# Output, query and memory-output rows by tokens, one more weight buffer, transposes in place of fold products

**Profile.** One profiled execution on the slowest core, in us unless ns is written; L12 is line 12 of the kernel. 1 busy time (PEld: TensorE's weight loads), 2 busy tenths in 40 slices (PEclk: granted clock), 3 DMA queues, 4 the chain that ended last, 5 costly groups with the idle time before them and its releaser, 6 DMA issues.

```text
span 575.5 us, 7151 instructions; the slowest of 8 cores (572.7 to 575.5 us)
## 1 busy us (share of the span) xinstructions
PE 564.1 (98%) x3074; PEld 408.9 (71%) x3074; DVE 256.7 (45%) x330; ACT 173.7 (30%) x229; POOL 82.7 (14%) x53
## 2 busy tenths in 40 slices
PE   8999999999999999999999999999999999999995
PEld 7887888888888888888888888737767447553331
DVE  3845655454453454354353353784872432031100
ACT  5734421221322321322313311672244231220011
POOL 0000699950000000000000000003650000000000
PEclk9999999999999999999999999999999999999999
DMA  8998322322221331232122231499648999999994
GB/s 235 280 327 293 119 95 73 121 99 74 106 114 73 93 127 74 81 140 73 65 82 74 75 145 73 147 288 347 244 147 269 303 338 342 346 342 346 332 338 151
DMA packets 18048, 106.29 MB, mean 185 GB/s; under 512 B 1889, under 2 KB 3297, under 8 KB 6114
## 3 DMA queue, kind: packets, MB, share of 16 engines
q1 hardware_dynamic: 18016, 105.84, 54.0%
q10 hardware_dynamic: 2, 0.00, 0.0%
HBM read 105.58 MB, written 0.26 MB: 184 GB/s over the span
## 4 chain that ended last, share of the span: by engine, by line
PE 90%; DMA 7%; DVE 1%; ACT 1%; SPq 0%; issue 0%
PE bank L1289 22%; PE bank L1291 22%; PE bank L1290 22%; DMA w_raw<-in_weights 7%; PE bank L1684 5%; PE bank L1297 5%; PE bank L1513 3%; PE bank L1303 3%; PE bank L1334 3%; PE bank L1661 1%; PE bank L1640 1%; PE bank L1398 1%; PE bank L1439 1%; PE bank L1698 0%; PE bank L1369 0%; PE bank L1358 0%
## 5 line engine op out<-in xcount | busy, mean ns | idle before, releaser
L1289 PE MATMUL bank<-n_hi,w_hi 128*128 128x512 f32 x352 | 138.6, 394 | 0.6 <-DVE up L915 0.6
L1290 PE MATMUL bank<-n_lo,w_hi 128*128 128x512 f32 x352 | 137.2, 390 | 0.0
L1291 PE MATMUL bank<-n_hi,w_lo 128*128 128x512 f32 x352 | 137.1, 390 | 0.0
L524 ACT ACTIVATE w_hi<-w_raw 128x2048 fp32r<-128x2048 f32 (+1 forms) x36 | 67.2, 1867 | 126.5 <-PE bank L1291 123.9
L872 DVE TENSOR_TENSOR w_lo<-w_raw,w_hi 128x2048 fp32r<-128x2048 f32 (+1 forms) x36 | 82.5, 2292 | 43.9 <-ACT w_hi L524 43.9
L1289 PEld LDWEIGHTS bank<-n_hi,w_hi 128*128 128x128 f32 x352 | 66.1, 188 | 15.9 <-issue 2.3
L1290 PEld LDWEIGHTS bank<-n_lo,w_hi 128*128 128x128 f32 x352 | 66.1, 188 | 14.0 <-issue 0.5
L1291 PEld LDWEIGHTS bank<-n_hi,w_lo 128*128 128x128 f32 x352 | 66.1, 188 | 13.7
L1289 PE MATMUL bank<-h_hi,w_hi 128*128 128x512 f32 x176 | 68.5, 389 | 0.0
L1290 PE MATMUL bank<-h_lo,w_hi 128*128 128x512 f32 x176 | 68.5, 389 | 0.0
L1291 PE MATMUL bank<-h_hi,w_lo 128*128 128x512 f32 x176 | 68.5, 389 | 0.0
(11 more groups left out here) (227 smaller groups left out, 572.0 us busy)
## 6 DMA issues: line engine op xcount, KB each, us to landing
w_raw<-in_weights SPq DMA_DIRECT2D x93, 1024.0 KB, 17.0
hT<-in_xT SPq DMA_DIRECT2D x8, 256.0 KB, 7.7
w_raw<-in_weights SPq DMA_DIRECT2D x8, 256.0 KB, 7.9
memT_raw<-in_memT SPq DMA_DIRECT2D x1, 1024.0 KB, 23.4
w_raw<-in_weights SPq DMA_DIRECT2D x2, 512.0 KB, 4.3
mem_raw<-in_mem SPq DMA_DIRECT2D x1, 1024.0 KB, 10.9
const<-in_constants SPq DMA_DIRECT2D x1, 352.5 KB, 13.6
u_rows<-in_final_gain SPq DMA_DIRECT2D x1, 256.0 KB, 11.9
```

Source lines behind the costliest of these rows:

```text
L524: act.activation(w_hi[HI_SLOT[n]][:, 0:w], w_raw[RAW_SLOT[n]][:, 0:w], ACT.Copy).then_inc(w_hi_act, 1)
L1289: pe.matmul(dst, w[0], x[0], start=first, stop=False)
L1290: pe.matmul(dst, w[0], x[1], start=False, stop=False)
L1291: return pe.matmul(dst, w[1], x[0], start=False, stop=last)
```

**Starting point.**

| what | us |
|---|---|
| time, median of 3 (lowest, highest) | 578.82 (578.37, 579.31) |
| the profiled execution: its own time | 577.75 |
| the profiled execution: span of its slowest core | 575.5 |
| spans of the 8 cores | 572.7 to 575.5 |
| TensorE busy | 564.1 (98% of the span) |
| VectorE busy | 256.7 (45%) |
| ScalarE busy | 173.7 (30%) |
| GpSimd busy | 82.7 (14%) |
| chain of waits: share of TensorE, of DMA | 90%, 7% |

**Task.**

```python
def memory_cross_attention(h, mem_n, w_xq, w_xkv, w_xo):
    bsz, seq, _ = h.shape
    m = mem_n.shape[1]
    q = (h @ w_xq).reshape(bsz, seq, X_HEADS, X_HEAD_DIM)
    k, v = jnp.split(mem_n @ w_xkv, 2, axis=-1)
    ...
    s = jnp.einsum("bshd,bmhd->bhsm", q, k).astype(jnp.float32) * (X_HEAD_DIM ** -0.5)
    p = jax.nn.softmax(s, axis=-1).astype(v.dtype)
    o = jnp.einsum("bhsm,bmhd->bshd", p, v).reshape(bsz, seq, D_MODEL)
    return o @ w_xo
...
    for l in range(DEPTH):
        h = h + 0.5 * swiglu_ffn(rms_norm(h, ffn1_norm[l]), ffn1_w_gu[l], ffn1_w_down[l])
        h = h + hybrid_mixer(rms_norm(h, mix_norm[l]), cos, sin, w_in[l], conv_w[l], conv_b[l],
                             conv_ln_g[l], conv_ln_b[l], lambda_q1[l], lambda_k1[l],
                             lambda_q2[l], lambda_k2[l], da_norm_g[l], w_out[l], l)
        h = h + memory_cross_attention(rms_norm(h, xattn_norm[l]), rms_norm(mem, mem_norm[l]),
                                       w_xq[l], w_xkv[l], w_xo[l])
        h = h + 0.5 * swiglu_ffn(rms_norm(h, ffn2_norm[l]), ffn2_w_gu[l], ffn2_w_down[l])
    return rms_norm(h, final_norm)
```

**Patch.** Five things are changed. (1) In `out`, `xq` and `xo` a weight tile is ordered so that each chunk of the contraction is multiplied with 256 columns into each half of the array; both halves hold finished sums, the copy to `rows` is 256 wide, and `turn_rows` (two transposes) takes the place of `fold_rows`. The query's norm is applied per token in that copy. (2) `RAW_BUFFERS` has one more buffer from the first key tile to the last `xk` tile, in memory that the queries' parts used, loaded once the queries are set; `o_r`, `squares`, two of the `taps_x` and others move. (3) Queries and conv windows are turned by transposes. (4) The positions are loaded to all 128 partitions by one DMA, and the matmul that spread them is gone. (5) The waits ahead of the `xv` tiles are one engine's each, the residual is reordered to the new layout, and ScalarE issues the store of its half of the output.

```diff
+RAW_BUFFERS += [(AT["k", 0] + 0.5, AT["xk", 3])]
...
-        squares = at("squares", E + 6 * KB, [P, DC, OWN])
-        o_r, xp = at("o_r", E + 8 * KB, [P, HEADS, OWN]), at("xp", E + 8 * KB, [P, 2, M])
+        o_r, xp = at("o_r", E, [P, HEADS, OWN]), at("xp", E + 8 * KB, [P, 2, M])
...
-        taps_at = [E + 8 * KB, E, E + 4 * KB]
+        taps_at = [squares_at, top[0] + 4 * KB + 4 * KB, E]
...
-        raw_at += [0, 16 * KB, 24 * KB, H, H + 8 * KB, norms_at, aT_at, TR + 8 * KB, ring, TR, 8 * KB, H + 16 * KB, TR]
+        raw_at += [0, 16 * KB, 24 * KB, H, H + 8 * KB, norms_at, aT_at, TR + 8 * KB, ring, TR, 8 * KB, H + 16 * KB, E + 4 * KB, TR]
...
+                elif s == SLOTS + 15:
+
+                    sp.wait_ge(q_set, 2)
...
+                    on_all = bass.AP(positions.tensor, positions.offset, [(0, P), (1, T)])
+                    sp.dma_start(pos_i[:, :], on_all).then_inc(pos_landed, 16)
...
-                w = M if kind == "xv" else T
-                act.activation(rows[:, 0, 0:w], bank[:, rows_bank((kind, b)), 0:w], ACT.Copy).then_inc(rows_act, 1)
+                w = T if kind == "xk" else M
+                if kind == "xq":
+                    act.wait_ge(token_r, 1)
+                act.activation(rows[:, 0, 0:w], bank[:, rows_bank((kind, b)), 0:w], ACT.Copy,
+                               scale=r_token if kind == "xq" else 1.0).then_inc(rows_act, 1)
...
-                dve.scalar_tensor_tensor(out=h_own[:, c0:c0 + 4, :], in0=folded_out(unit), scalar=factor,
-                                         in1=h_own[:, c0:c0 + 4, :], op0=ALU.mult, op1=ALU.add).then_inc(own_added, 1)
+                dve.tensor_tensor(by_half(h_own, b), turned_rows(*unit), by_half(h_own, b), ALU.add).then_inc(own_added, 1)
...
-            def fold_rows(kind, b):
-                rows_copied(kind, b)
-                for c in range(4):
-                    last = in_halves(bank[:, fold_bank((kind, b)), c * OWN:(c + 1) * OWN],
-                                     rows[:, UNIT[kind, b] % 2, c * P:(c + 1) * P], fold_1)
-                last.then_inc(folded, 1)
...
-                    last = own_product(bank[:, rows_bank(unit), :], c, x[:, c, :], own_cols(n, k * 4 * P, 4 * P), DC)
+                    for a in range(2):
+                        last = pe.matmul(bank[own_half(a), rows_bank(unit), 0:M], x[:, c, :], own_cols(n, (2 * k + a) * M, M),
+                                         start=c == 0, stop=c == DC - 1)
...
-                        last = in_halves(bank[:, 0, c0:c0 + OWN], t[0:OWN, h * P:(h + 1) * P], ident[0:OWN, 0:OWN])
+                        last = pe.transpose(bank[:, 0, c0:c0 + OWN], t[0:OWN, h * P:(h + 1) * P], ident[0:OWN, 0:OWN])
...
-                    last = in_halves(bank[:, 1, c * CW:(c + 1) * CW], u_rows[0:CONV_ROWS, c * P:(c + 1) * P],
-                                     ident[0:CONV_ROWS, CONV_ROWS - CW:CONV_ROWS])
+                    last = pe.transpose(bank[:, 1, c * CONV_ROWS:(c + 1) * CONV_ROWS], u_rows[0:CONV_ROWS, c * P:(c + 1) * P],
+                                        ident[0:CONV_ROWS, 0:CONV_ROWS])
...
-                        pe.matmul(bank[:, 5, :], ones[0:1, :], pos_f[:, :], start=True, stop=True).then_inc(pos_lam_spread, 1)
...
-                    if i % 2 == 0:
-                        pe.wait_ge(mixed_act, i // 2 + 1)
-                        pe.wait_ge(mixed_dve, i // 2 + 1)
+                    pe.wait_ge((mixed_act, mixed_dve)[i % 2], i // 2 + 1)
```

More of the change, by code:

```diff
@@ L258, in more @@
             return t
+        squares_at = top[0]
         ss, sq = more("ss", [P, T]), more("sq", [P, T])
@@ L283, in hybrid_layer @@
         fold = at("fold", top[0], [P, HEADS, OWN])
-        pos_i = at("pos_i", top[0], [1, T], I32)
+        pos_i = at("pos_i", top[0], [P, T], I32)
         conv_g, u_rows = more("conv_g", [P, T]), more("u_rows", [P, T])
-        pos_f, y_gain = u_rows[0:1, :], u_rows
+        pos_f, y_gain = u_rows, u_rows
+        squares = at("squares", top[0], [P, DC, OWN])
         u_win = more("u_win", [P, CC, CW])
@@ L290, in hybrid_layer @@
         sq_parts = more("sq_parts", [P, 2, OWN])
-        own_r, ln_r = more("own_r", [P, OWN]), more("ln_r", [P, OWN])
+        ln_r = more("ln_r", [P, OWN])
         fold_signed = more("fold_signed", [P, 2, OWN])
@@ L391, in gain, with by_half @@
             return over(par[:, g + c0:g + c0 + n], n)
-        def folded_out(unit):
-            return bank[:, fold_bank(unit), 0:4 * OWN].rearrange("p (c q) -> p c q", c=4)
         def turned_rows(kind, b):
-            n = {"xk": 4, "xv": 2}[kind]
+            n = 4 if kind == "xk" else 2
             return bank[:, fold_bank((kind, b)), 0:n * P].rearrange("p (j a q) -> p a j q", j=n, a=2)
+        def by_half(t, b):
+            return t[:, 4 * b:4 * b + 4, :].rearrange("p (a j) q -> p a j q", a=2)
         def query_columns(h):
@@ L477, in load @@
                     sp.wait_ge(pv_done, 1)
-                elif s in (SLOTS + 10, SLOTS + 15):
+                elif s == SLOTS + 15:
+                    sp.wait_ge(q_set, 2)
+                elif s in (SLOTS + 10, SLOTS + 16):
                     sp.wait_ge(own_n_done, DC)
@@ L513, in _ @@
                     sp.dma_start(y_gain[:, :], final_gain).then_inc(y_gain_landed, 16)
-            for to, done in ((0, y_act), (T // 2, y_dve)):
-                sp.wait_ge(done, 1)
-                sp.dma_start(out[:, to:to + T // 2], y[:, to:to + T // 2]).then_inc(y_stored, 16)
+            sp.wait_ge(y_dve, 1)
+            sp.dma_start(out[:, T // 2:T], y[:, T // 2:T]).then_inc(y_stored, 16)
             sp.wait_ge(y_stored, 32)
@@ L602, in own_root @@
                 act.wait_ge(own_stat, phase + 1)
-                act.activation((own_r[:, :], r_token)[phase], bank[:, 0, 0:(OWN, 1)[phase]], ACT.Sqrt, bias=eps,
-                               scale=1.0 / D).then_inc(own_std, 1)
+                act.activation(r_token, bank[:, 0, 0:1], ACT.Sqrt, bias=eps, scale=1.0 / D).then_inc(own_std, 1)
             def memory_squares(t):
@@ L628, in xo_copy @@
                 act.wait_ge(folded, UNIT["xv", b] + 1)
-                act.activation(op_b[:, 4 * b:4 * b + 4, :].rearrange("p (a j) q -> p a j q", a=2), turned_rows("xv", b),
-                               ACT.Copy).then_inc(xo_copied, 1)
+                act.activation(by_half(op_b, b), turned_rows("xv", b), ACT.Copy).then_inc(xo_copied, 1)
             def gate_silu(u, n):
                 if u == 0:
-                    act.wait_ge(token_r, 1)
+                    act.wait_ge(token_r, 2)
                 else:
@@ L654, in after @@
                     if i == GROUP - 1:
-                        act.wait_ge(pos_lam_spread, 2)
+                        act.wait_ge(pos_lam_spread, 1)
                         act.activation(lam_exp, bank[:, 4, 0:2], ACT.Exp).then_inc(lam_exped, 1)
@@ L687, in after @@
                     act.wait_ge(u_turned, 1)
-                    act.activation(u_win[:, :, :], bank[:, 1, 0:CC * CW].rearrange("p (c t) -> p c t", c=CC),
-                                   ACT.Copy).then_inc(u_copied, 1)
+                    windows = bank[:, 1, 0:CC * CONV_ROWS].rearrange("p (c t) -> p c t", c=CC)
+                    act.activation(u_win[:, :, :], windows[:, :, CONV_ROWS - CW:CONV_ROWS], ACT.Copy).then_inc(u_copied, 1)
                     act.activation(table_in, eps, ACT.Exp)
@@ L792, in after @@
                     act.activation(y_r, bank[:, 0, 0:1], ACT.Sqrt, bias=eps, scale=1.0 / D).then_inc(own_std, 1)
-                    act.wait_ge(token_r, 2)
+                    act.wait_ge(token_r, 3)
                     act.wait_ge(y_gain_done, 1)
                     act.activation(y[:, 0:T // 2], y_gained[:, 0:T // 2], ACT.Copy, scale=y_r).then_inc(y_act, 1)
+                    act.wait_ge(y_act, 1)
+                    act.dma_start(out[:, 0:T // 2], y[:, 0:T // 2]).then_inc(y_stored, 16)
             act.wait_ge(consts_set, 2)
             act.activation(table_in, eps, ACT.Copy)
-            act.dma_start(pos_i[:, :], positions).then_inc(pos_landed, 16)
             act.wait_ge(par_landed, 16)
@@ L859, in _ @@
                 taps = bass.AP(tap.tensor, tap.offset, [tap.ap[0], (0, OWN // 2), (CC, TAPS)])
-                if m == 1:
+                if m == 2:
                     pool.wait_ge(q_set, 2)
@@ L980, in copy_rows, with add_own @@
                     dve.wait_ge(folded, u - 1)
[L981 to L985, removed]
+                w = T if kind == "xk" else M
+                if kind == "xq":
+                    dve.wait_ge(token_r, 1)
+                    dve.tensor_scalar(rows[:, 1, 0:w], bank[:, rows_bank((kind, b)), 0:w], r_token, None,
+                                      ALU.mult).then_inc(rows_dve, 1)
+                else:
+                    dve.tensor_copy(rows[:, 1, 0:w], bank[:, rows_bank((kind, b)), 0:w]).then_inc(rows_dve, 1)
+            def add_own(phase, b):
+                unit = (("out", "xo")[phase], b)
```

(51 more changed lines are left out.)

**Estimate beforehand.** The prediction took the weight stream to bound the end: 3.1 + 0.9 + 0.7 = 4.7 us earlier, about half a microsecond lost, so 4.3 us less. It forecast 574.5 us, range 572.6 to 577.3 us.

**Outcome.** Change in run time: -0.96%.

The changed kernel takes 573.36 us (median of five) beside 578.82 us before: a ratio of 0.9904, 95% interval 0.9889 to 0.9920, or 5.5 us less. The prediction was 574.5 us. The profiled execution took 572.75 us; its spans by core are 568.1 to 570.7 us.

What follows compares the result with a forecast made beforehand.

Steps and rivals of the forecast that it cites:

- The end is set by the weight stream: Near the kernel's end: TensorE waits three times for weights, 2.5 us together, while DMA is 98% busy from 446 us.
- The extra buffer falls into the trough from 417 to 446 us: Where DMA is only 64% busy at 207 GB/s: one more tile loads there, taking 3.1 us from the saturated stretch.
- The stream ends 4.7 us earlier: 3.1 us for the tile, 1.6 us for TensorE's earlier releases: End of the weight loads: 3.1 us from one tile, 0.9 us from the positions, 0.7 us from queries and conv windows.
- The stream stays the limit: At the kernel's end: TensorE gains 5.6 us, the weight loads 4.7 us, so the loads still set the end.
- Row turns: In the out, query and memory-output tiles: two transposes replace the fold, 0.25 us saved in each of six, 1.5 us.
- half-width passes are neutral: In the same tiles: 256-column passes cost as much as 512-column ones, 0.45 us per 1,024 columns in both.
- The positions product: Ahead of the trough: its two passes of 1.1 us busy go, about 0.9 us in sequence.
- Queries and windows turned by transposes: Ahead of the trough: three times the difference between sixteen 64-column passes and two transposes, 0.69 against 0.44 us, so 0.7 us.
- half a microsecond that was to be lost: In the weight loads: about half a microsecond lost where the extra tile is not a full tile of lead.
- On TensorE's side: Whole kernel: 2.5 us of waits, 1.6 us of earlier work and 1.5 us in six row turns, 5.6 us.
- The forecast for the other side: Twelve output, query and memory-output tiles each lose 0.3 us to doubled weight loads, no lead gained: 581.5 us; slower 0.05.

**Why the prediction was right in direction and size, and where its terms missed.**

The 5.5 us have two causes of about equal size: the extra weight buffer, and TensorE's earlier arrival at each tile. With the buffer alone, the kernel before fell to 0.9946 of its time (3.1 us), and every one of its waits for weights, 1.4 to 2.7 us by core, was gone. With everything but the buffer it fell to 0.9955 (2.6 us), and TensorE still waited 2.5 us for weights in the mean of the cores. The last weight tile landed 3.7 us earlier with the buffer alone, 1.7 us earlier with everything but the buffer, and 4.7 us earlier with both.

**"The end is set by the weight stream" was right for the kernel before.** Putting one tile back into the busy end of the stream, by leaving the buffer out of the changed kernel, made the last weights land 3.0 us later and the time 0.5% longer, with TensorE's work the same. The busy stretch from 446 us on runs at 335 GB/s in the changed kernel with a DMA share of 0.99. The Trainium skill, on the page "DMA: Bandwidth & Descriptors", section "Where 436 GB/s comes from", names about 358 GB/s as the limit of HBM for one core; by that, 335 GB/s is close to what can be had, and the trace agrees in that no slice of the changed kernel's tail shows more than 350 GB/s.

**"The extra buffer falls into the trough from 417 to 446 us" was wrong in place, right in effect.** In that stretch the queue moved 213 GB/s before and 216 GB/s after on core 3. The tile was loaded just ahead of it: from 380 to 417 us the rate rose from 299 to 329 GB/s, which is 1.1 MB. For the forecast this made no difference, since only the stretch that the tile leaves counts.

**"The stream ends 4.7 us earlier: 3.1 us for the tile, 1.6 us for TensorE's earlier releases" was right, in part by luck.** The sum came out as 4.7 us. The tile gave 3.0 us with the rest of the change in place and 3.7 us without it. The rest gave 1.7 us, but not as counted: the shorter front end saved 2.2 us instead of 1.6 us, and the start lost about 1.0 us in the mean of the cores. That the buffer alone also took 3.1 us off the time doesn't confirm the size of the tile's term, as TensorE and not the stream ended last there. It gained its waits and what each wait costs behind it: from the first to the last product of the second down projection TensorE takes 19.00 to 19.09 us on the cores of the changed kernel that never wait for weights, and, the waits taken off, 19.22 us on those that wait once and 19.66 us on the slowest core before, which waits three times. So a wait costs about another 0.22 us, and three waits of 2.5 us together cost 3.2 us.

**"The stream stays the limit" was only half right.** In the changed kernel four cores never wait for weights and the others wait 0.3 to 1.1 us; TensorE and the stream now end nearly together. With the buffer alone no core waits for the stream at all. So TensorE's terms matter too, and these were mis-sized or missing:

- *Row turns, said to save 0.25 us each, 1.5 us in all:* with the old row form put back the stages differ by 0.26 us. The step that failed is the claim that half-width passes are neutral, and with it the reading of savings from durations (0.69 and 0.44 us), which include the tail of a row that overlaps the next one. Start to start, the turn shrank from 0.52 to 0.37 us, while the products ahead of it grew from 5.16 to 5.28 us for three tiles. The rows that the prediction read show this as well when taken from start to start: 0.448 us per 1,024 columns at 256 wide, 0.434 us at 512 wide, where it had 0.45 us for both. The 0.26 us even hold 0.6 us of waits for VectorE that only the old form has; without them the new form would have been about 0.4 us slower.
- *The positions product, said to save 0.9 us:* it saved 1.1 us where it stood, but all of the first part of the kernel starts later. In the profiled executions of the three kernels with the 256 KB load of the positions to all partitions the first token sums start at 32.4 us in the mean of the cores, in the three with the 2 KB load at 31.4 us. The large load can't be the cause of all of it. It is issued at 12.4 us or later in the mean of the cores, and the first product of the first feed-forward block already starts later by then, at 8.0 us in the mean of the three kernels instead of 7.5 us. Behind the load VectorE stands still, here on core 6 of the changed kernel:

```profile
DVE u_rows L1277 <- DMA pos_i<-in_positions: 3.1, 1, 3.1
```

  Next in VectorE's order is the low part of the third tile's weights, and TensorE waited for it on that core:

```profile
PE bank L1297 <- DVE w_lo L881: 1.4, 1, 1.4
```

  Such waits are 0.4 us in the mean of the cores with the large load and 0.04 us with the small one. The waits for the first high parts are longer too, 1.1 us beside 0.7 us. With VectorE's wait for the positions moved behind the third tile's work, the waits for the low part were gone, but the token sums started only 0.2 us earlier, at a lowered clock. How much of the later start belongs to the load stays open.
- *Queries and windows turned by transposes, said to save 0.7 us:* they saved 1.1 us, 0.44 us of it at the queries and 0.62 us at the windows. From the token sums to the first `out` tile the change takes 2.2 us off, and all of it comes back when the old positions, queries and windows are put back (414.9 us again).
- *Not counted at all:* three things. The `xv` tiles no longer wait for VectorE's share of the mixed memory (0.4 us and a restart, 0.6 us in all, the same with the old row form). With each half of the output's store issued by an engine of its own, the end of the span follows the start of the last product by 5.1 us on most cores instead of 5.4 us, in all four profiled kernels that have this. And the residual's eight products, which used to fill one array half after the other, now alternate. Before, core 6:

```profile
509.65 1.95 PE L1684 MATMUL bank<-w_raw,op_a 128*64 128x512 f32 x8
511.39 1.20 PE L1497 MATMUL bank<-const,h_own 128*64 128x128 f32 x13
512.33 0.64 PE L1684 MATMUL bank<-w_raw,op_a 128*64 128x512 f32 x1
512.44 0.49 PE L1497 MATMUL bank<-const,h_own 128*64 128x128 f32 x3
512.76 1.88 PE L1684 MATMUL bank<-w_raw,op_a 128*64 128x512 f32 x7
514.57 0.34 PE L1490 MATMUL bank<-const,hidden 64*128 64x64 f32 x2
```

  and after, core 3:

```profile
507.47 1.94 PE L1675 MATMUL bank<-w_raw,op_a 128*64 128x512 f32 x8
509.22 1.07 PE L1491 MATMUL bank<-const,h_own 128*64 128x128 f32 x16
510.10 1.91 PE L1675 MATMUL bank<-w_raw,op_a 128*64 128x512 f32 x8
511.94 0.34 PE L1484 MATMUL bank<-const,hidden 64*128 64x64 f32 x2
```

  The same work takes 4.47 us instead of 4.92 us from the first row to the last, and 4.47 us also with the old row form put back; no run changed the order alone. The Trainium skill, page "TensorEngine Tiling (Array Packing)", section "Key Properties", says that tiles of the array work independently and in parallel. The trace agrees: the sixteen records of the residual take 0.88 us from the first start to the next row when they alternate between the halves, and 1.37 us, one record of another product among them, when they fill one half after the other.

Put together for the core that was slowest before: the start lost 0.6 us, the positions product and the turned queries and windows gave 2.2, the `xv` wait 0.6, the row form about 0.3, the residual 0.45, and the stretch of the down tiles to the end 2.1 us. Of these 2.1 us, 1.75 us are waits for weights, 0.2 us the restart behind one of them and the rest the store. That is 5.0 us of span, beside 4.3 us forecast. The forecast went by the stream, 4.7 us less half a microsecond that was to be lost and was not; that term had no row behind it. On TensorE's side it had 5.6 us, and that this came near 5.0 us is in part luck. Too high by 2.6 us were the row turns (1.2 us), the start (0.6 us) and the waits for weights, of which 0.8 us remained. Too low by 2.0 us were the `xv` wait and the residual (1.05 us), the positions with the turned queries and windows (0.6 us), and the restart with the store (0.35 us).

The forecast for the other side, that doubled weight loads would cost 0.3 us in each of the twelve tiles and end at 581.5 us, did not come about. The passes did get longer, but by 0.04 us a tile (5.28 against 5.16 us for three), and four `out` and four `xq` tiles with their turns take 16.74 us beside 16.78 us.

**What to carry to other kernels.**

When a stream is saturated at the end and has a trough before it, count the bytes of one more buffer against the saturated rate, and then count TensorE's terms with the same care, since the two limits soon meet: here the buffer alone already left TensorE ending last. To check the stream's side, read when the last tile lands and not the time alone. A wait that goes away gives back more than its own length, here 0.22 us more. Read savings between neighbouring instructions from start to start, not from the durations of pipelined rows. Look at what stands behind the first reader of a load that grows, here from 2 KB to 256 KB, in that engine's order.

**What the hardware showed that was not expected.**

- The load of one row of 512 positions to 128 partitions landed 16.1 us after its issue on the slowest core of the changed kernel (14.0 to 16.3 us by core), against 13.6 us for the 352.5 KB of constants ahead of it; VectorE stood 1.1 to 4.1 us for it on the cores of three kernels.
- Each time TensorE had waited for a weight tile in the second down projection, it lost 0.22 us beyond the wait: in the changed kernel the stretch from the first to the last product, the waits taken off, is 19.00 us on three cores without a wait, 19.22 us on three with one and 19.44 us on one with two.
- Transposes of 64 rows are cheaper than counted: the queries' sixteen products in two halves ran as two groups of 0.68 and 0.63 us, and eight transposes run as 0.46 and 0.41 us.
- With two array halves in use, eight products of 128 columns that fill one half after the other cost 0.45 us more than the same eight in alternation.
